# A two-layer trunk on eight cores: broadcast rows made by TensorE, late tiles in two bank pairs, norms in halves, token sums on VectorE

## What was changed

Five things are done. (1) `pool_scale` and two gains are loaded as one row each, and TensorE spreads each over 128 partitions with a matmul by a row of ones; before, a GpSimd DMA broadcast each. The two gains are copied out of PSUM by ScalarE. (2) The root mean square of the third tile (`first_root(2)`) and its table come before the edges and the second tile's split. (3) Tiles 5 and 7 of the first stage are turned in banks 6 and 7 and not in 4 and 5, and the last calls of VectorE are put in another order. (4) In the first Strassen slice `classic_taps(1, 1)` and `split_w` come after the sum that the fourth product waits for, and `make_gated(1)` further back; in the last pair of the up-projection the token sums are made on VectorE in step 5 of the down-projection and stored, with no accumulating DMA. (5) For the last four tiles of the down-projection the squares and gains are taken in halves, the left half ahead, and the second norm's scale and the add of x are one step.

```diff
--- before.py
+++ after.py
...
+            def first_row(ap):
+                return ap.rearrange("(o n) -> o n", o=1)
+            sp.dma_start(pool_scale_b[0:1, :], first_row(pool_scale)).then_inc(rows_in, 16)
+            sp.dma_start(gain_post[0:1, :], first_row(norm_gain[0, 1])).then_inc(rows_in, 16)
+            sp.dma_start(gain_pre[0:1, :], first_row(norm_gain[0, 2])).then_inc(rows_in, 16)
             maps = pool_w.rearrange("g (c p) n -> p (g c) n", p=P)
...
-            pool.dma_start(pool_scale_b[:, :], row(pool_scale)).then_inc(scale_in, 16)
-            pool.wait_ge(edge_in, 16)
-            pool.dma_start(gain_post[:, :], row(norm_gain[0, 1])).then_inc(gain_in, 16)
-            pool.dma_start(gain_pre[:, :], row(norm_gain[0, 2])).then_inc(gain_in, 16)
...
                 if i % 2 == 0:
                     pool.dma_start(g_scr[i][:, half1], src[:, half1]).then_inc(g_stored[0], 16)
                     if i == FT - 2:
-                        pool.wait_ge(slice_done, DOWN0 + LATE_STORES)
+                        return
                     pool.dma_start(sum_scr[3][j], src[:, half0]).then_inc(g_stored[0], 16)
                     pool.dma_start(sum_scr[1][j], src[:, half0]).then_inc(g_stored[0], 16)
                     pool.dma_start(sum_scr[2][j], src[:, half1]).then_inc(g_stored[0], 16)
                     pool.wait_ge(g_stored[0], EVEN_STORES * j + 64)
                     pool.dma_start(sum_scr[3][j], src[:, half1], accum_op=ALU.add).then_inc(g_stored[0], 16)
+                    return
+                if i == FT - 1:
+                    even, odd = conv[0][:, 1, :], conv[1][:, 1, :]
+                    pool.wait_ge(sums_made, sums_by(TOKEN_SUMS_STEP - 1) + 1)
+                    pool.wait_ge(slice_done, DOWN0 + LATE_STORES)
+                    pool.dma_start(sum_scr[2][j], odd[:, half0]).then_inc(sums_stored, 16)
+                    pool.dma_start(sum_scr[4][j], odd[:, half1]).then_inc(sums_stored, 16)
+                    pool.dma_start(sum_scr[3][j], even[:, half1]).then_inc(g_stored[0], 16)
+                    pool.dma_start(g_scr[i], src).then_inc(g_stored[1], 16)
+                    pool.dma_start(sum_scr[1][j], even[:, half0]).then_inc(g_stored[1], 16)
                     return
                 pool.dma_start(sum_scr[1][j], src[:, half0], accum_op=ALU.add).then_inc(g_stored[1], 16)
                 pool.dma_start(g_scr[i], src).then_inc(g_stored[1], 16)
...
-            FIRST_IDLE, SECOND_IDLE, X2_IDLE = 11, 5, 16
+            FIRST_IDLE, SECOND_IDLE, X2_IDLE = 9, 5, 16
...
+            def spread(row, bank):
+                for n in range(2):
+                    last = mm(ps[:, bank + n, :], ones[0:1, :], row[0:1, n * HALF:(n + 1) * HALF], start=True, stop=True)
+                last.then_inc(rows_spread, 1)
             pe.wait_ge(eps_done, 1)
             keep_busy(FIRST_IDLE, 5)
+            pe.wait_ge(rows_in, 48)
+            spread(pool_scale_b, SCALE_BANK)
+            spread(gain_post, 4)
             pool_mix(0)
+            pe.wait_ge(gain_kept, 1)
             keep_busy(SECOND_IDLE, 5)
             pool_project(0)
-            pe.wait_ge(small_in, 16)
+            pe.wait_ge(edge_in, 48)
+            pe.wait_ge(pw_scaled, G)
             mix_edges()
+            spread(gain_pre, mix_bank(0))
             pool_mix(1)
             for m in range(1, TT + 3):
+                if m == 1:
+                    pe.wait_ge(gain_kept, 2)
                 if m + 1 < TT:
                     pool_mix(m + 1)
                 if m < TT:
...
                     begin(0, 0, 1, 1)
                 t = m - 3
                 if 0 <= t < TT:
-                    if t >= 1:
+                    if t == TH + 1:
+                        pe.wait_ge(yn_done, TT)
+                    elif t > TH + 1:
+                        pe.wait_ge(a_done, t - 1)
+                    elif t >= 1:
                         pe.wait_ge(a_done, t)
-                    transposes(t, y_stp[:, t % 4, :], 4)
+                    transposes(t, y_stp[:, t % 4, :], first_turn_bank(t))
...
+            def spread_gain(gain, count, bank):
+                act.wait_ge(rows_spread, count)
+                run(gain[:, :], pair(bank), ACT.Copy).then_inc(gain_kept, 1)
             first_root(0)
+            spread_gain(gain_post, 2, 4)
             pool_high(0)
             for g in range(G):
                 ks = slice(g * GC, (g + 1) * GC)
                 act.wait_ge(pw_scaled, g + 1)
                 run(pw_hi[:, ks, :], pw_raw[:, ks, :], ACT.Copy).then_inc(pw_hi_done, 1)
-            act.wait_ge(edge_in, 16)
+            act.wait_ge(edge_in, 48)
             pool_root(x_edge[:, :], stat[:, 1, 6:8], edge_root)
             first_root(1)
+            spread_gain(gain_pre, 3, mix_bank(0))
+            first_root(2)
             act.wait_ge(edge_mixed, 1)
             run(edge[:, :, :].rearrange("p (b k) n -> p b (k n)", b=2), edge_psum, ACT.Copy).then_inc(edge_done, 1)
             pool_high(1)
-            first_root(2)
...
                     act.wait_ge(drained_v, 4 * TH + t + 1)
-                    root(TT + t, y_st1[:, t - TH, :], 0, y_root)
+                    chain.mark(run(junk[:, 0:HALF], base_y[:, t - TH, :], ACT.Square, accum_out=stat[:, t, 0:1]))
+                    chain.wait()
+                    run(stat[:, t, 1:2], stat[:, t, 0:1], ACT.Sqrt, scale=1.0 / d, bias=stat[:, t, 7:8]).then_inc(y_root, 1)
+            def left_square(t):
+                act.wait_ge(drained_v, 3 * TH + t + 1)
+                chain.mark(run(junk[:, 0:HALF], y_st1[:, t - TH, 0:HALF], ACT.Square, accum_out=stat[:, t, 6:7]))
+                chain.wait()
+                run(stat[:, t, 7:8], stat[:, t, 6:7], ACT.Identity, scale=1.0 / d,
+                    bias=stat[:, 0, 7:8]).then_inc(left_squared, 1)
...
+                if LEFT_STEP <= n < LEFT_STEP + TH:
+                    left_square(TH + n - LEFT_STEP)
                 if n >= STEPS_DOWN - 3:
...
+            def sum_last_tokens():
+                half0, half1 = slice(0, HALF), slice(HALF, SEQ)
+                even, odd = conv[0][:, 0, :], conv[1][:, 0, :]
+                sum1, sum3 = conv[0][:, 1, half0], conv[0][:, 1, half1]
+                sum2, sum4 = conv[1][:, 1, half0], conv[1][:, 1, half1]
+                dve.wait_ge(mult_done, FT)
+                chain.mark(tt(sum1, even[:, half0], odd[:, half0], ALU.add))
+                chain.mark(tt(sum3, even[:, half0], even[:, half1], ALU.add))
+                chain.wait(1)
+                chain.mark(tt(sum2, even[:, half1], sum1, ALU.add))
+                chain.wait()
+                tt(sum4, odd[:, half1], sum2, ALU.add).then_inc(sums_made, 1)
             def make_sums(n):
                 product, k = down_step(n)
                 raw = raw_of(DOWN0 + n)
+                if n == TOKEN_SUMS_STEP:
+                    sum_last_tokens()
                 if difference_made(n):
                     j = DIFFERENCE_STEPS.index(n)
                     wait_raw(dve, DOWN0 + n)
...
-                              in1=pool_scale_b[:, g * GW:(g + 1) * GW], op0=ALU.mult, op1=ALU.mult)
+                              in1=pair(SCALE_BANK)[:, g * GW:(g + 1) * GW], op0=ALU.mult, op1=ALU.mult)
...
             scale_table(1)
+            scale_table(2)
             pool_low(1)
-            scale_table(2)
-            for m in range(1, TT + 5):
-                u = m - 2
-                if 0 <= u < TT:
-                    if u == 0:
-                        dve.wait_ge(gain_in, 32)
-                    if u >= 4:
-                        dve.wait_ge(tr_done, u - 3)
-                    norm_y(u, pair(2 + 4 * (u % 2)), y_stp[:, u % 4, :])
-                u = m - 5
-                if 0 <= u < TT:
-                    take_transposes(u, 4)
-                if 1 < m < TT:
-                    pool_low(m)
+            def first_norm_y(u):
+                if u == 0:
+                    dve.wait_ge(gain_kept, 2)
+                if u >= 4:
+                    dve.wait_ge(tr_done, u - 3)
+                norm_y(u, pair(2 + 4 * (u % 2)), y_stp[:, u % 4, :])
+            def first_norm_h(u):
+                norm_h(u, x_p[:, u, :], y_stp[:, u % 4, :])
+            scale_table(3)
+            for m in range(2, TT):
+                first_norm_y(m - 2)
+                if m >= 5:
+                    take_transposes(m - 5, 4)
+                pool_low(m)
                 if m + 2 < TT:
                     scale_table(m + 2)
-                if 0 <= m - TT + 1 < 2:
-                    split_w(m - TT + 1)
-                u = m - 3
-                if 0 <= u < TT:
-                    norm_h(u, x_p[:, u, :], y_stp[:, u % 4, :])
+                if m == TT - 1:
+                    split_w(0)
+                if m >= 3:
+                    first_norm_h(m - 3)
+            take_transposes(TH - 1, 4)
+            first_norm_y(TT - 2)
+            first_norm_h(TH + 1)
+            first_norm_y(TT - 1)
+            split_w(1)
```

(127 more changed lines are left out.)

## The computation

```python
def rms_norm(x, gain):
    var = jnp.mean(x * x, axis=-1, keepdims=True)
    return x * lax.rsqrt(var + EPS) * gain

def conv_glu(h, w_up, conv_w, conv_b, w_down):
    u = h @ w_up                                  # 1024 -> 2 * 2816
    up = jnp.pad(u, ((0, 0), (2, 0), (0, 0)))
    c = conv_b
    for tap in range(3):
        c = c + up[:, tap:tap + s] * conv_w[tap]
    gate, val = jnp.split(c, 2, axis=-1)
    return (jax.nn.silu(gate) * val) @ w_down

for layer in range(2):
    g = norm_gain[layer]
    h = rms_norm(x, g[0])
    m = pool_mixer(h, pool_w[0], pool_scale[0]) if layer == 0 else retention(h, ...)
    x = x + rms_norm(m, g[1])
    h = rms_norm(x, g[2])
    x = x + rms_norm(conv_glu(h, w_up[layer], ...), g[3])
```

## The kernel as it stood

| what | us |
| --- | --- |
| median of 3 runs | 1130.98 (1130.9 to 1134.45) |
| the profiled execution's own time | 1135.14 |
| its span, slowest core | 1133.3 |
| the eight cores' spans | 1120.3 to 1133.3 |
| TensorE busy in the span | 1086.8 (96%) |
| VectorE busy | 763.1 (67%) |
| ScalarE busy | 476.2 (42%) |
| GpSimd busy | 313.8 (28%) |

### Its profile

One profiled execution on the slowest core, in us unless ns is written; L12 is line 12 of the kernel. 1 busy time (PEld: TensorE's weight loads), 2 busy tenths in 40 slices (PEclk: granted clock), 3 DMA queues, 4 the chain that ended last, 5 costly groups with the idle time before them and its releaser, 6 DMA issues.

```text
span 1133.3 us, 15725 instructions; the slowest of 8 cores (1120.3 to 1133.3 us)
## 1 busy us (share of the span) xinstructions
PE 1086.8 (96%) x6252; PEld 956.3 (84%) x6252; DVE 763.1 (67%) x950; ACT 476.2 (42%) x702; POOL 313.8 (28%) x340
## 2 busy tenths in 40 slices
PE   5899899999999999999889999989998999999998
PEld 5898788888888888887668888889888999999996
DVE  3697989988988898877566778883444301424367
ACT  3873544444444443534344337461215212124355
POOL 2359335555455346110100003110004000301120
PEclk7999999999999999999989999999999999999999
DMA  9630364545555645447868876853328526988892
GB/s 262 220 131 19 103 157 101 165 108 137 143 131 135 145 129 163 107 127 233 244 154 247 260 220 185 255 186 98 109 80 286 198 75 188 334 278 267 295 303 83
DMA packets 71330, 200.02 MB, mean 177 GB/s; under 512 B 8344, under 2 KB 9752, under 8 KB 71256
## 3 DMA queue, kind: packets, MB, share of 16 engines
q1 hardware_dynamic: 51448, 140.50, 39.8%
q0 software_dynamic: 19808, 58.50, 19.6%
HBM read 162.01 MB, written 42.73 MB: 181 GB/s over the span
## 4 chain that ended last, share of the span: by engine, by line
PE 83%; DVE 7%; DMA 6%; ACT 2%; issue 1%; SPq 1%; POOL 0%; DVEq 0%; POOLq 0%; ACTq 0%
PE ps L960 21%; PE ps L962 21%; PE ps L961 21%; PE ps L1224 15%; DMA w_corner<-in_weights 3%; DMA x_edge<-in_x 1%; DVE ring_lo L1785 1%; PE ps L1019 1%; DMA h_f<-h_scratch 1%; PE ps L1266 1%; PE ps L996 1%; DVE y_st L1794 1%; DVE y_st L1799 1%; DVE a_lo L1811 1%; DVE w_lo L1756 1%
## 5 line engine op out<-in xcount | busy, mean ns | idle before, releaser
L960 PE MATMUL ps<-a_hi,w_hi 128*128 128x512 f32 (+1 forms) x416 | 149.7, 360 | 0.3 <-DVE w_lo L1756 0.3
L962 PE MATMUL ps<-a_hi,w_lo 128*128 128x512 f32 (+1 forms) x416 | 148.3, 356 | 0.0
L961 PE MATMUL ps<-a_lo,w_hi 128*128 128x512 f32 (+1 forms) x416 | 148.3, 356 | 0.0
L960 PE MATMUL ps<-ring_hi 128*128 128x512 f32 x308 | 121.9, 396 | 10.1 <-DVE ring_lo L1783 9.9
L961 PE MATMUL ps<-ring_lo,ring_hi 128*128 128x512 f32 x308 | 120.9, 393 | 0.0
L962 PE MATMUL ps<-ring_hi,ring_lo 128*128 128x512 f32 x308 | 120.9, 392 | 0.0
L1881 DVE SCALAR_TENSOR_TENSOR conv<-u_t,cols,conv 128x1023 f32<-128x1023 f32 x80 | 104.5, 1306 | 18.7 <-ACT conv L1503 17.2
L960 PE MATMUL ps<-t_hi,sum_hi 128*128 128x512 f32 x240 | 93.4, 389 | 0.0
L961 PE MATMUL ps<-t_lo,sum_hi 128*128 128x512 f32 x240 | 93.4, 389 | 0.0
L962 PE MATMUL ps<-t_hi,sum_lo 128*128 128x512 f32 x240 | 93.4, 389 | 0.0
L960 PEld LDWEIGHTS ps<-a_hi,w_hi 128*128 128x128 f32 x416 | 78.7, 189 | 12.0 <-issue 0.4
(11 more groups left out here) (296 smaller groups left out, 2586.4 us busy)
## 6 DMA issues: line engine op xcount, KB each, us to landing
w_raw<-in_weights SPq DMA_DIRECT2D x94, 512.0 KB, 4.8
raw_more<-in_weights SPq DMA_DIRECT2D x48, 512.0 KB, 7.9
sum_scratch<-conv POOLq DMA_DIRECT2D x66, 256.0 KB, 4.4
w_own<-in_weights SPq DMA_DIRECT2D x32, 512.0 KB, 7.0
w_raw<-sum_scratch SPq DMA_DIRECT2D x44, 256.0 KB, 4.1
w_raw<-in_weights SPq DMA_DIRECT2D x44, 256.0 KB, 4.8
w_raw<-g_scratch SPq DMA_DIRECT2D x33, 256.0 KB, 4.0
g_scratch<-conv POOLq DMA_DIRECT2D x11, 512.0 KB, 5.5
```

Source lines behind the costliest of these rows:

```text
L960: mm(dst, lhs[0], rhs[0], start=start, stop=False, skip_group_check=more)
L961: mm(dst, lhs[0], rhs[1], start=False, stop=False, skip_group_check=more)
L962: return mm(dst, lhs[1], rhs[0], start=False, stop=stop, skip_group_check=more)
```

## Forecast, written ahead of the run

TensorE, busy 96% of the span, was taken as the bound, so only its gaps pay. Terms of 5, 1.5, 5, 5 and 2 us gave 18.5, kept as 15: 1116 us, 8 in 10 between 1107 and 1125.

## Timing with the edit

Run time went down by 0.72%.

The changed kernel takes 1124.05 us (median; 1132.06 for the kernel before in the same comparison), a ratio of 0.9928 with a 95% interval of 0.9907 to 0.9949: 8.0 us faster, where 1116 us, 15 us less, was forecast. One of the five runs of each kernel fell into a slower state, with a lower clock on some cores (1170.22 and 1161.95 us), and the ratio leaves these two out. The profiled execution took 1125.06 us, with spans of 1109.2 to 1123.2 us by core.

A forecast was written before the change was run, and what follows sets the result against it.

The forecast's parts named there:

- the down-projection's 5 us: Down-projection: most of 9.9 us of waits for ring operands come while accumulating DMAs crowd the loads; without them, 5 us gained.
- the late tiles: Late tiles of the first stage: of 3.4 us of waits perhaps 1.5 us gained, since GpSimd's token sums set what follows.
- the first Strassen slice: First Strassen slice: VectorE's new order removes TensorE's 4.0 us "issue" wait and some low-clock matmuls, 5 us gained.
- The start: Up to the third tile's projection: broadcasts go, spreads cost time, waits for mix tables mostly go; net about 5 us gained.
- the row spreads: At the start: six 128x512 spreads take about 11 us; four push the first mix to about 14 us, projection at about 17.
- the third tile's earlier table: At the start: with this table ahead, the 4.0 us of waits for mix tables mostly go.
- the GpSimd bound: Late tiles of the first stage: GpSimd is busy 19.2 of 20 us there and its token sums set what follows.
- The 3.5 us that it took off the sum: Whole kernel: 18.5 us kept as 15, because removed waits partly reappear behind the next engine, VectorE late in the down-projection.
- Late norms: Last norms: 2 of the 2.9 us of waits gained.
- The fear that VectorE would be short of time late in the down-projection: Late down-projection: VectorE is busy 19.9 of 20 us and gets more work, so removed waits partly reappear there.

## Review

### Why the prediction was right in direction and twice too large

**Main cause.** The change gains 9.6 us on the mean of the cores and 8.0 us in the time of the slowest; the forecast's terms came to 18.5 us, of which it kept 15. The gain comes from three places: 4.0 us at the start (up to the third tile's projection), 3.4 us in the late norms (those of the last four tiles, beside layer two's first slices), and 2.8 us of the stretch between the third tile's projection and the third Strassen slice; the other stages lost 0.6 us. That last stretch and the down-projection are where the missing half is. In the first, TensorE lost its gaps, but what comes behind them hardly moved: GpSimd's token sums, a chain of 24 operations and 39 us without a real pause, ended only 1.8 us earlier, and VectorE's first step on them, the low parts, started 81.7 us behind the third tile's projection before the change and 81.9 us after it. From that step to the third Strassen slice it took 45.8 us before and 42.9 us after; with VectorE's old order in the first Strassen slice put back alone, 45.7 us. So the new order is all that the stretch gained: the first Strassen slice got 4.3 us shorter and the next one 4.1 us longer. With one of GpSimd's six operations per tile left out, the stretch became 5.0 us shorter with the instructions of the other engines unchanged. In the second, the DMAs that were removed were not what the loads waited for.

The 1124.05 us lie 1 us inside the upper end of the range that was given (1107 to 1125 us). That is luck more than mechanism: of the five terms, the down-projection's 5 us came to nothing, and the late tiles and the first Strassen slice, 6.5 us together, gave 2.8 us.

**The start: near in size, 4.0 us for 5, but made up otherwise.** The prediction had the row spreads push the first mix to about 14 us and the first projection start at 17 us instead of 20.9, and the third tile's earlier table take most of 4.0 us of waits for mix tables. On the mean of the cores the first projection starts at 17.9 us instead of 22.0, so the whole gain is there already. Two steps were off. One is the pace at which TensorE works there: on five cores the spreads cost what was estimated (7.4 us for the first two rows), on the other three 4.0 to 4.6 us, mostly at the high clock, and on all eight the first mix behind them took 3.6 to 3.8 us, at the low clock, where it had taken 2.05 us on five cores before the change. ScalarE splits the pool weights behind that mix, so the first projection started at 19.2 us on five cores and at 15.6 to 15.9 us on three. The other is the table: TensorE's waits for mix tables, 4.0 to 6.3 us by core before, are gone, but the second tile's projection starts 4.9 us earlier and the third tile's only 4.0 us, as on seven cores a new wait of 1.1 us, for VectorE's `a_lo`, stands ahead of the mix between them. No run separated the parts of the start; in five traced executions with the new start, of this kernel and of the four that undo another part of the change or shorten the sums, it took 39.9 to 40.5 us, 43.9 before.

**Late tiles: the doubt was right, the 1.5 us were not.** The prediction took 1.5 of 3.4 us of waits for transposes, since GpSimd's sums set what follows. TensorE gained 2.6 us up to the first Strassen slice, and none of that was kept: with all turns in one bank pair again, TensorE reached the second slice of the up-projection 4.1 us later and the third Strassen slice 0.7 us earlier.

**First Strassen slice: the gain was given back in the next one.** The prediction said of TensorE's 4.0 us wait there: "with the new order it goes, and some matmuls at the low clock with it: 5 us". The wait went and the slice gained 4.3 us, near the forecast, but the work that was moved back on VectorE (two taps, a split and the gating, some 5 us) stood ahead of the next slice's sums, where TensorE then waited 2.7 us and ran on at the low clock. With the old order put back alone the stretch to the third slice was 2.9 us longer, so that is what the order is worth. The prediction named the GpSimd bound one stretch earlier and didn't carry it on to this one; it also didn't ask whether VectorE, busy 19.8 of 20 us there, had any room for the moved work. The 3.5 us that it took off the sum, for removed waits that reappear behind the next engine, were right in kind, but it looked for them late in the down-projection.

**Down-projection: wrong, 0.1 us for 5.** The step that failed most is that of TensorE's 9.9 us of waits for split weights (the ring) "most come while accumulating DMAs crowd the loads". The 9.9 us were core 5's in that one execution; from 500 to 600 us the eight cores waited 3.3 to 9.9 us before the change, 5.0 on the mean, and 3.8 to 7.4, 5.4 on the mean, after it. They wait for rows of weights, and with the accumulating DMAs put back alone the first two products took 67.87 us, 67.80 in the changed kernel. The core on which a wait is largest had been taken for all.

**Late norms: mechanism right, too small.** The prediction took 2 us of the 2.9 us that TensorE waited for normed tiles; all eight cores gained 3.4 us. On core 5 these waits are down to 0.3 us, and VectorE's work per tile behind the last product is shorter by the halves that are done ahead; no run undid this part. The fear that VectorE would be short of time late in the down-projection came to nothing: its last five products take 154.06 us, 153.94 before.

**What stays open.** Ring waits and the last stages differ by several us from core to core and execution to execution; which core ends last, and so some of the 8.0 us, is decided there, and no run isolated it.

### What to carry to other kernels

A wait that ends on the engine one wants to speed up is worth only what the chain behind its releaser gains: before moving work back on VectorE, find what stands next in its queue and how long the next consumer can wait. An engine of 28% busy time can bound a stretch in which it is busy all the time, so read the releasers' own busy time in the stretch. And price a wait from all cores, never from the slowest alone: it can be the slowest just because its wait is the longest, as with the 9.9 us here (5.0 on the mean of the cores).

### What the hardware showed that was not expected

**Matmuls over one partition and the clock.** Before the change, sixteen instructions of the first mix took 2.05 us on core 5 (0.128 us each) behind 22 products that read all 128 partitions. In the changed kernel they took 3.78 us (0.236 us each), the pace of the 1.2 GHz level, though TensorE had been busy since 1.06 us: eighteen such products, then eight instructions that read one partition each for 7.4 us. The ten filler products behind the mix, 1.77 us, are the first to run faster. By TensorE: Matmul & The Clock Gate of the Trainium skill (Part 1, What's actually happening) the clock follows how busy TensorE has been; by busy time alone the mix would have run at the high level here, as it had with a pause of 0.8 us ahead of it, and taken 1.7 us less. The measurement decides. The profile's granted clock of 1.00 for the first 20 us of this core says nothing of the mix, as its record of the clock begins only at 16.9 us.

Core 0 of the same execution shows the fall itself. There the clock had risen to 2.4 GHz behind the eighteen products: from 5.5 to 8.8 us, within the one-partition instructions, it is 1.00, from 8.9 to 12.2 us, within the mix, 0.50, and TensorE is busy in all of both stretches. The eight instructions took 4.0 us and the mix again 3.61 us. So on all eight cores, and on all cores of four more kernels with the same start, the mix began at the pace of the low level behind these eight instructions, whether the clock had risen before them or not. No run changed the number of partitions alone, so that it is the reason is not shown.

**GpSimd and VectorE side by side.** The same tensor_tensor of 128x512 on GpSimd took 1.29 us or 2.27 us. The timelines of core 5 before the change show what VectorE did meanwhile:

```profile
112.11 2.27 POOL L760 TENSOR_TENSOR t_f<-t_f,a_lo 128x512 f32<-128x512 f32 x1
114.34 1.29 POOL L762 TENSOR_TENSOR t_f<-t_f,a_hi 128x512 f32<-128x512 f32 x1
115.70 1.30 POOL L764 TENSOR_TENSOR t_f<-t_f,a_lo 128x512 f32<-128x512 f32 x1
```

```profile
110.91 2.31 DVE L1756 TENSOR_TENSOR w_lo<-w_raw,w_hi 128x1024 fp32r<-128x1024 f32 x1
113.15 5.10 DVE L1881 SCALAR_TENSOR_TENSOR conv<-ps,cols,conv 128x1023 f32<-128x1023 f32 x4
```

Beside `w_lo`, which reads two tensors from SBUF, both are slow (`w_lo` takes 1.22 us at other times); beside the taps, which read PSUM and one SBUF tensor, GpSimd is fast. GPSIMD Engine Reference of the Trainium skill (1. Specifications) says that GpSimd shares its SBUF interfaces with VectorE and contends with instructions of two SBUF inputs; this trace agrees, with 2.27 against 1.29 us. It bears on the main cause: GpSimd's 24 operations took 38.8 us instead of 37.1, 1.7 us more at a place where VectorE then waited 3.2 us for them, and 37.6 us with all turns back in one bank pair. That VectorE's work, packed closer around them, is the reason is argued from these durations and was not tested.
